# A solve split around a weight rest, a memory norm moved behind two merge levels, and constant products in TensorE's waits

## The chip, the cores and the metric

The kernel runs on the eight cores of one Trainium2 chip. Each core is one copy of the same program on its own input, with no traffic between them. The time is the device time of the slowest core in microseconds (us). Engines are named as in the profile: PE (TensorE products, with its weight loads PEld), DVE (VectorE), ACT (ScalarE), POOL (GpSimd) and SP (the queue that issues all DMAs). All of a core's work is in float32 or in a rounded float32 kind ("fp32r") that PE multiplies faster.

## The reference

One decoder layer on 1024 tokens of width 1024, and a final norm:

```python
def hybrid_layer(x, mem, ...):
    h = rms_norm(x, norm_mix_g)
    z = h @ w_in                                   # 27 column tiles of 128
    o_gla  = gla_mixer(z[..., :N_GLA_COLS], ...)   # gated linear attention, chunks
    o_rwkv = rwkv7_mixer(z[..., N_GLA_COLS:], ...) # recurrence over tokens, 8 heads of 64
    x = x + concatenate([o_gla, o_rwkv]) @ w_out
    x = x + memory_cross_attention(rms_norm(x, norm_mem_x_g),
                                   rms_norm(mem, norm_mem_g), wq, wkv, wo)
    x = x + swiglu_ffn(rms_norm(x, norm_ffn_g), w_gate_up, w_down)
    return x
```

The memory has 256 tokens, and its norm `rms_norm(mem, norm_mem_g)` depends on no token. The recurrence `S_t = S_{t-1} diag(w_t) + (S_{t-1} a_t) b_t^T + v_t k_t^T` is computed by chunks of 128 tokens, and each chunk needs the inverse of a unit triangular 128x128 matrix per head.

## The kernel before

Core n owns 128 output tokens and recomputes the state over all tokens before them. The program has three stages, each closed by a barrier of all engines.

**Projection** (`project_gla`). The normed input and each weight tile are split into a high part (rounded to fp32r) and a low part (the rest), and each product is done as high x high, high x low and low x high (L418). `PLAN` lists the 27 weight tiles in the order of work; the last five are `v2, r2, v3, r3, g_lo0`, number 22 to 26. The tiles `v` are whole (1024 tokens, two halves), the `r` and `g_lo` ones are of 130 tokens only. For tile n, ACT rounds the weights (`round_w`, L442), POOL subtracts (`rest_w`, L558), PE multiplies, DVE takes the result out of PSUM and, with ACT (L549), mixes it with the token before. `round_w(n)` waits for the products of tile n-2, since the high and low parts have two buffers. Between tiles, `between` puts the first pieces of the recurrence on each engine: the keys of chunks 0 and 1. Of chunk 1 these are on ACT the roots of the key norms (L1451), `sigmoids` (L1444, L1446), the exponentials of the decays (L1474 to L1479) and `keep_keys` (L1491); on PE `cumsum` (L1169), which waits for `sigmoids`, and `turn_keys` (L1189), which waits for DVE's `decays` (L1716 to L1720).

**The first solve.** POOL inverts the 16x16 diagonal blocks of chunk 0 (`solve`, 14 steps of a product L1610 and an addition L1613, then a memset L1616), once SP has brought them into its layout (`spread`). It stands in POOL's program between `rest_w(25)` and `rest_w(26)`; `merges` (L1627) follows.

**Recurrence** (`rwkv`). Every engine runs `core(c, prev, after, nxt)` for the eight chunks: Gram products of chunk c+1, the keys of chunk c+2, three merge levels that grow the inverse from 16 to 128 rows (a `join`, ACT's and DVE's copies `turn` and `pt`, then `left`), and the update of the state with chunk c-1. The memory's keys and values are computed in the gaps (`Memory`). In chunk 0 the memory is first normed: ACT squares it and takes the root (`norm_roots`, L859, L861), DVE inverts (`norm_rstd`), ACT scales (`norm_scale`, L870), PE transposes in two parts (`norm_tensor`, L877), DVE applies the gain (`norm_gain`). After the last chunk, `close` finishes the recurrence's output.

**Tail** (`tail`). One token tile goes through the output projection, the cross-attention and the feed-forward part. Its 45 weight units of 1 MB come through a ring of buffers that SP fills (L1939) as soon as DVE has made the low part of the unit that lay there (L2246). ACT rounds each unit (L2163), and PE multiplies (L2052 high parts, L2055 low). Between the weight products stand the transposes (L2065), the scores (L2084), the softmax on ACT and DVE, and the product with the values (L2095).

## Time and profile before

| | us |
|---|---|
| median of 3 runs | 800.77 (799.04 to 806.25) |
| profiled execution | 797.63 |
| its span, slowest core (core 2) | 795.9 |
| core 6 | 795.8 |
| the other six cores | 774.9 to 791.6 |
| PE busy | 693.0 (87%) |
| DVE, ACT, POOL busy | 403.0, 351.2, 198.3 |
| mean granted clock of PE, core 2 | 0.901 |

The span runs from a core's first to its last instruction; the execution lasts 1.7 us longer. A granted clock of 1.00 is 2.4 GHz, 0.50 is 1.2 GHz, and a mean between them mixes the two. Core 2 is in the projection until 303.9 us, in the recurrence until 610 us and in the tail until the end.

### The profile page before, as it was taken

Reading aid. Unit: us, or ns where it says so; the run is one execution under the profiler, and the core shown is the slowest. Engines: PE = TensorE matmul, PEld = TensorE weight load, DVE = VectorE, ACT = ScalarE, POOL = GpSimd, SP = SyncE. Lnnn points to the kernel's source line nnn. Section 1 sums busy time; section 2 is a strip of 40 time slices with the busy share of each in tenths; the row PEclk is TensorE's granted clock in tenths of the full one; section 3 lists DMA queues with packets and bytes.
Section 4 is the critical chain, followed back from the end, with each engine's and each line's share of the span. In section 5 each row is a group of like instructions: output and inputs, shape, how many; then the busy total and the mean of one; then the engine's idle time right before and its main releaser. Section 6 shows DMA issues by size and latency. Waiting matters only on the chain. (4 is left out here: it accounts for less than half of the span.)

```text
span 795.9 us, 14115 instructions; the slowest of 8 cores (774.9 to 795.9 us)
## 1 busy us (share of the span) xinstructions
PE 693.0 (87%) x5986; PEld 589.5 (74%) x5986; DVE 403.0 (51%) x506; ACT 351.2 (44%) x499; POOL 198.3 (25%) x330
## 2 busy tenths in 40 slices
PE   2699999999999966989989898899984686799995
PEld 2588898877778754879778797788873465588884
DVE  2321311134376553565676676743316653679884
ACT  3715121122363527355645564422323442587773
POOL 2832323312124180605072552705000000000000
PEclk9998979999999977568999999998876887899998
DMA  6422111201002106000012003001213990589990
GB/s 194 173 75 80 54 54 54 79 27 54 27 27 85 29 4 219 9 8 12 9 16 107 8 9 117 10 7 19 101 54 104 335 353 1 211 260 329 345 382 30
DMA packets 34080, 80.98 MB, mean 102 GB/s; under 512 B 20433, under 2 KB 21474, under 8 KB 27234
## 3 DMA queue, kind: packets, MB, share of 16 engines
q1 hardware_dynamic: 34018, 80.09, 30.6%
q8 instruction: 47, 0.77, 0.4%
q14 instruction: 15, 0.12, 0.1%
HBM read 78.50 MB, written 1.57 MB: 101 GB/s over the span
## 5 line engine op out<-in xcount | busy, mean ns | idle before, releaser
L418 PE MATMUL banks<-proj_h_hi,proj_w_hi 128*128 128x512 f32 (+2 forms) x344 | 131.2, 381 | 11.7 <-POOL proj_w_lo L558 7.1
L418 PE MATMUL banks<-proj_h_lo,proj_w_hi 128*128 128x512 f32 (+2 forms) x344 | 128.2, 373 | 0.0
L418 PE MATMUL banks<-proj_h_hi,proj_w_lo 128*128 128x512 f32 (+2 forms) x344 | 128.1, 372 | 0.0
L2246 DVE TENSOR_TENSOR tail_w_lo<-ring,tail_w_hi 128x2048 fp32r<-128x2048 f32 x45 | 102.4, 2289 | 29.5 <-ACT tail_w_hi L2163 29.4
L558 POOL TENSOR_TENSOR proj_w_lo<-proj_w,proj_w_hi 128x512 fp32r<-128x512 f32 x54 | 70.6, 1329 | 175.1 <-ACT proj_w_hi L442 174.9
L2163 ACT CAST tail_w_hi<-ring 128x2048 fp32r<-128x2048 f32 x45 | 85.6, 1910 | 35.9 <-PE tail_bank L2055 16.9
L418 PEld LDWEIGHTS banks<-proj_h_hi,proj_w_hi 128*128 128x128 f32 x344 | 68.8, 200 | 23.5 <-issue 7.8
L442 ACT CAST proj_w_hi<-proj_w 128x512 fp32r<-128x512 f32 x54 | 30.8, 618 | 123.9 <-PE banks L418 123.8
L418 PEld LDWEIGHTS banks<-proj_h_hi,proj_w_lo 128*128 128x128 f32 x344 | 68.8, 200 | 10.8
L1610 POOL TENSOR_TENSOR shared<-shared 64x14 f32<-64x14 f32 (+6 forms) x112 | 38.7, 346 | 151.6 <-DMA shared<-raw_blocks 143.5
L418 PEld LDWEIGHTS banks<-proj_h_lo,proj_w_hi 128*128 128x128 f32 x344 | 69.0, 200 | 10.0 <-issue 0.2
L2052 PE MATMUL tail_bank<-tail_w_hi,tail_a_hi 128*128 128x512 f32 (+1 forms) x128 | 51.5, 407 | 15.4 <-ACT tail_w_hi L2163 11.0
L2052 PE MATMUL tail_bank<-tail_w_hi,tail_a_lo 128*128 128x512 f32 (+1 forms) x128 | 50.4, 399 | 0.0
L2052 PEld LDWEIGHTS tail_bank<-tail_w_hi,tail_a_hi 128*128 128x128 f32 x128 | 25.8, 202 | 21.1 <-issue 11.1
L1613 POOL TENSOR_TENSOR shared<-shared 64x14 f32<-64x14 f32 (+6 forms) x112 | 39.2, 350 | 8.8
L722 DVE TENSOR_TENSOR shared<-banks,rstd 128x1024 f32<-128x1024 f32 x7 | 8.6, 1224 | 57.0 <-PE banks L418 57.0
L2055 PE MATMUL tail_bank<-tail_w_lo,tail_a_hi 128*128 128x512 f32 (+1 forms) x128 | 34.0, 392 | 0.0
L1189 PE MATMUL banks<-consts,shared 128*128 128x128 f32 x96 | 19.2, 362 | 14.7 <-DVE shared L1720 14.0
L1627 POOL TENSOR_TENSOR shared<-shared,consts 128x256 f32<-128x256 f32 x32 | 30.1, 969 | 0.0
L2052 PEld LDWEIGHTS tail_bank<-tail_w_hi,tail_a_lo 128*128 128x128 f32 x128 | 26.0, 203 | 4.8
L2055 PEld LDWEIGHTS tail_bank<-tail_w_lo,tail_a_hi 128*128 128x128 f32 x128 | 24.5, 200 | 5.4 <-DVE tail_w_lo L2246 0.4
L401 PE MATMUL banks<-consts,z_rwkv 128*128 128x128 f32 x64 | 13.5, 390 | 16.9 <-DMA z_rwkv<-in_x 15.8
(344 smaller groups left out, 1452.8 us busy)
## 6 DMA issues: line engine op xcount, KB each, us to landing
ring<-in_units SPq DMA_DIRECT2D x53, 1024.0 KB, 10.2
proj_w<-in_w_in SPq DMA_DIRECT2D x27, 512.0 KB, 3.3
z_rwkv<-in_x SPq DMA_DIRECT2D x8, 512.0 KB, 13.0
raw_blocks<-rwkv_gm SPq DMA_DIRECT2D x40, 8.0 KB, 1.6
rwkv_gm<-solved_blocks SPq DMA_DIRECT2D x40, 8.0 KB, 1.7
consts<-in_consts SPq DMA_DIRECT2D x1, 576.0 KB, 3.9
shared<-raw_blocks SPq DMA_DIRECT2D x8, 64.0 KB, 2.1
solved_blocks<-shared SPq DMA_DIRECT2D x8, 64.0 KB, 1.9
```

Of the source, the lines that this page charges most:

```text
L401: mm = nc.tensor.transpose(turn_b[:, c % 2, f, :], tok[:, c, f * P:(f + 1) * P], k.const["ident"])
L418: mm = nc.tensor.matmul(bank[:, u, h, 0:width], a[:, u, kt, :], b[:, kt, cols], start=(kt == 0 and m == 0), stop=(kt == KD - 1 and m == 2))
L442: nc.scalar.copy(w_hi[:, n % 2, ks], w[:, n % RAW, ks]).then_inc(w_rounded, 1)
L558: nc.gpsimd.tensor_tensor(w_lo[:, n % 2, ks], w[:, n % RAW, ks], w_hi[:, n % 2, ks].bitcast(F32), ALU.subtract).then_inc(w_split, 1)
L1189: ins = nc.tensor.transpose(bank[:, n, f * P:(f + 1) * P], x[:, f, :], k.const["ident"])
L1610: tt(product, y[:, above, j:j + 1].to_broadcast(shape), y[:, j:j + 1, after].to_broadcast(shape), ALU.mult).then_inc(t.solving, 1)
L1613: tt(y[:, above, after], y[:, above, after], product, ALU.add).then_inc(t.solving, 1)
L1627: nc.gpsimd.tensor_tensor(t.merge[:, lv, HS[g], :], t.nmat[:, HS[g], :], masks(k.const[f"merge{width}"], 4), ALU.mult).then_inc(t.gram_poo ...
L2052: mm(bank[:, b, 0:width], a[i * per + kt], whi[:, kt, :], start=(i + kt == 0 and a is hi), stop=False)
L2055: ins = mm(bank[:, b, 0:width], hi[i * per + kt], wlo[:, kt, :], start=False, stop=(i == units - 1 and kt == per - 1))
L2163: copy(w_hi[:, (n - first_unit) % SPLIT, :], raw[:, 0, :]).then_inc(w_rounded, 1)
L2246: tt(w_lo[:, u, :], ring.unit(dve, n, UNIT)[:, 0, :], w_hi[:, u, :].bitcast(F32), ALU.subtract).then_inc(w_split, 1)
```

## The change

Five edits.

1. `solve` takes a part of its steps. The first seven steps of the first solve now stand ahead of `rest_w(25)`, the other seven and the memset behind it, then `rest_w(26)`.
2. On ACT `sigmoids(1)` is issued behind tile `r2` instead of behind `v2`.
3. In chunk 0, ACT issues `norm_roots` behind the copies of level 0 and `norm_scale` behind those of level 1; DVE's `norm_rstd` moves to level 1 and its first `norm_gain` behind level 1; PE's transposes move from levels 0 and 2 to level 2 and to behind the last level.
4. PE issues four products of constants (`ident` with 512 columns of constants, float32) behind the last memory product of `close`. Nobody reads their result.
5. In the tail PE issues eleven more of them: two and one around the transposes of x1, one ahead of those of q, three behind the scores, one behind the product with the values, two and one around the transposes of x2.

```diff
@@ projection, ACT
                     elif at == end_of("v2"):
                         keys.key_roots(1)
+                    elif at == end_of("r2"):
                         keys.sigmoids(1)
@@ projection, POOL
-                for n in range(2, n_w - 1):
+                for n in range(2, n_w - 2):
                     rest_w(n)
-                solve(nc, pool, t, 0)
+                solve(nc, pool, t, 0, slice(0, 7))
+                rest_w(n_w - 2)
+                solve(nc, pool, t, 0, slice(7, None))
                 rest_w(n_w - 1)
@@ close, PE
         memory.product(pe, LAST, 1, 1)
+        for _ in range(4):
+            mm(bank[:, 0, :], const["ident"], k.idle, start=True, stop=True)
@@ core, PE
             if lv == 0:
                 if c:
                     memory.product(pe, c - 1, 0, 0)
-                else:
-                    memory.norm_tensor(pe, 0)
@@
                 if c:
                     memory.product(pe, c - 1, 1, 0)
                 else:
-                    memory.norm_tensor(pe, 1)
+                    memory.norm_tensor(pe, 0)
@@
         if c:
             memory.product(pe, c - 1, 1, 1)
+        else:
+            memory.norm_tensor(pe, 1)
@@ core, ACT
-        if c == 0:
-            memory.norm_roots(act)
...
-        if c == 0:
-            memory.norm_scale(act)
@@
             if lv == 0:
                 if c:
                     memory.keep(act, c - 1, 0)
+                else:
+                    memory.norm_roots(act)
@@
             elif lv == 1:
...
+                else:
+                    memory.norm_scale(act)
                 if nxt is not None:
                     keys.keep_v(nxt)
@@ tail, PE
+                def idle(n, b):
+
+                    for _ in range(n):
+                        mm(bank[:, b, :], k.const["ident"], k.idle, start=True, stop=True)
+
                 dve("mix_lo1")
                 for n in range(2):
                     rows_times(f"out{n}", (each(a_hi), each(a_lo)), 4 + n)
+                idle(2, 2)
                 dve("x1_1")
                 turn_rows(lambda f: res[:, f * P:(f + 1) * P], 6, "x1_turn")
+                idle(1, 2)
                 dve("x1_lo1")
...
+                idle(1, 4)
                 act("q0")
...
+                idle(3, 2)
                 dve("probs")
...
+                idle(1, 4)
                 dve("o_lo1")
...
+                idle(2, 6)
                 dve("x2_1")
                 turn_rows(lambda f: res[:, f * P:(f + 1) * P], 4, "x2_turn")
+                idle(1, 6)
                 dve("x2_lo1")
@@ block_kernel
+        k.idle = con[:, 0:HALF]
```

On POOL, in the last third of the solve of chunk 0, the low part of tile 26 stood behind the memset, ahead of `merges`; before:

```order
L1610 TENSOR_TENSOR shared<-shared 64x2x13
L1613 TENSOR_TENSOR shared<-shared 64x2x13
L1610 TENSOR_TENSOR shared<-shared 64x14
L1613 TENSOR_TENSOR shared<-shared 64x14
L1616 MEMSET shared 64x16
L558 TENSOR_TENSOR proj_w_lo<-proj_w,proj_w_hi 128x512 x2
L1627 TENSOR_TENSOR shared<-shared,consts 128x256 x4
```

After the change the middle of the solve reads as follows (line 559 is `rest_w`, 1619 and 1622 are the solve's two lines):

```order
L1619 TENSOR_TENSOR shared<-shared 64x9x6
L1622 TENSOR_TENSOR shared<-shared 64x9x6
L1619 TENSOR_TENSOR shared<-shared 64x8x7
L1622 TENSOR_TENSOR shared<-shared 64x8x7
L559 TENSOR_TENSOR proj_w_lo<-proj_w,proj_w_hi 128x512 x2
L1619 TENSOR_TENSOR shared<-shared 64x7x8
L1622 TENSOR_TENSOR shared<-shared 64x7x8
L1619 TENSOR_TENSOR shared<-shared 64x6x9
```

The low part of tile 25 has moved into the solve; the order behind the last step is unchanged.

On ACT, from the roots of chunk 1's key norms (L1451) to the exponentials of its decays; before:

```order
L1451 ACT_TABLE_LOAD
L1451 ACTIVATE shared<-banks 128x512
L1444 ACT_TABLE_LOAD
L1444 ACTIVATE shared<-shared 128x512
L1446 ACTIVATE shared<-shared 128x512
L442 CAST proj_w_hi<-proj_w 128x512 x2
L549 ACTIVATE proj_diff<-proj_diff,stay 128x128
L1474 ACT_TABLE_LOAD
L1474 ACTIVATE shared<-banks 128x512
```

After, with the roots at line 1456 and the sigmoids at 1449 and 1451:

```order
L1456 ACT_TABLE_LOAD
L1456 ACTIVATE shared<-banks 128x512
L442 CAST proj_w_hi<-proj_w 128x512 x2
L550 ACTIVATE proj_diff<-proj_diff,stay 128x128
L1449 ACT_TABLE_LOAD
L1449 ACTIVATE shared<-shared 128x512
L1451 ACTIVATE shared<-shared 128x512
L1479 ACT_TABLE_LOAD
L1479 ACTIVATE shared<-banks 128x512
```

The rounding of tile 25 and the mixing of tile `r2` have moved ahead of the sigmoids.

On ACT at the start of chunk 0, from the copy of the Gram products to the level copies; before:

```order
L1501 COPY rwkv_nx<-banks 64x2x4x64
L859 ACTIVATE z_rwkv,mem_early_total<-rwkv_gm 128x8x128
L859 ACTIVATE z_rwkv,mem_early_total<-rwkv_abk 128x8x128
L861 ACT_TABLE_LOAD
L861 ACTIVATE mem_early_root<-mem_early_total,eps 128x2
L1451 ACTIVATE shared<-banks 128x512
L870 ACTIVATE rwkv_gm<-rwkv_gm,mem_early_rstd 128x1024
L870 ACTIVATE rwkv_abk<-rwkv_abk,mem_early_rstd 128x1024
L1438 ACT_TABLE_LOAD
L1438 ACTIVATE shared<-z_rwkv 64x128
L1439 COPY shared<-z_rwkv 64x128
L1444 ACT_TABLE_LOAD
```

After, with the level copies at line 1564:

```order
L1443 ACT_TABLE_LOAD
L1443 ACTIVATE shared<-z_rwkv 64x128
L1444 COPY shared<-z_rwkv 64x128
L1449 ACT_TABLE_LOAD
L1449 ACTIVATE shared<-shared 128x512
L1451 ACTIVATE shared<-shared 128x512
L1564 COPY rwkv_qp<-banks 128x128 x2
L862 ACTIVATE z_rwkv,mem_early_total<-rwkv_gm 128x8x128
L862 ACTIVATE z_rwkv,mem_early_total<-rwkv_abk 128x8x128
L864 ACT_TABLE_LOAD
L864 ACTIVATE mem_early_root<-mem_early_total,eps 128x2
L1564 COPY rwkv_qp<-banks 128x128 x2
```

The norm of the memory (L862, L864) has moved from ahead of the lora terms (L1438 before, L1443 now) to behind the copies of level 0, and a table load more is issued.

## Rows read from the trace of the kernel before

**Rows 1.** Part 4 of the page: the chain that ended last, by line
```profile
PE tail_bank L2052 7%; PE tail_bank L2055 3%; PE tail_bank L2124 3%; DMA ring<-in_units 2%; PE tail_bank L2129 1%; ACT tail_w_hi L2163 1%; PE tail_bank L2065 1%; PE tail_bank L2084 1%; PE tail_bank L2095 1%; DVE tail_res L2261 0%; PE tail_bank L2111 0%; DVE tail_a_lo L2251 0%; ACT tail_e L2186 0%; DVE tail_hT L2256 0%; DVE tail_res L2327 0%
```

**Rows 2.** Engines by stretch; us, busy (instructions) of each engine, granted clock, DMA share, GB/s
```profile
295.00:304.00 9.00, 8.02 (x36) 7.42 (x36) 0.65 (x2) 2.16 (x4) 4.05 (x6) 0.51 0.11 16
304.00:312.00 8.00, 5.98 (x106) 4.12 (x106) 3.88 (x7) 5.96 (x10) 0.00 (x0) 1.00 0.80 285
...
317.00:340.00 23.00, 20.97 (x223) 19.03 (x224) 12.45 (x23) 8.13 (x18) 12.08 (x33) 0.50 0.07 13
344.00:352.00 8.00, 6.92 (x103) 5.69 (x98) 6.49 (x10) 4.78 (x6) 0.00 (x0) 0.93 0.01 2
602.50:613.50 11.00, 0.09 (x1) 0.00 (x0) 8.85 (x12) 3.03 (x4) 0.00 (x0) 0.73 0.17 38
...
684.20:690.50 6.30, 1.19 (x9) 0.86 (x8) 5.46 (x7) 3.06 (x5) 0.00 (x0) 0.92 0.90 311
690.50:696.10 5.60, 5.53 (x13) 4.37 (x14) 2.48 (x3) 2.67 (x3) 0.00 (x0) 0.50 0.12 48
696.10:780.00 83.90, 83.90 (x402) 70.40 (x402) 71.79 (x40) 63.93 (x42) 0.00 (x0) 1.00 0.91 313
```

**Rows 3.** TensorE by time, end of the projection; start us, us, [idle before]
```profile
278.96 1.05 PE L1169 MATMUL banks<-cum_w,shared 128*128 128x129 f32 x8
...
295.22 0.45 PE L418 MATMUL banks<-proj_h_hi,proj_w_hi 128*128 128x130 f32 x1 [7.10 <-POOL proj_w_lo L558]
```

**Rows 4.** GpSimd by time, same stretch
```profile
277.81 2.58 POOL L558 TENSOR_TENSOR proj_w_lo<-proj_w,proj_w_hi 128x512 fp32r<-128x512 f32 x2 [5.70 <-ACT proj_w_hi L442]
...
293.76 0.12 POOL L1616 MEMSET shared<- 64x16 f32 x1
```

**Rows 5.** ScalarE by time, end of the projection
```profile
276.60 0.63 ACT L1446 ACTIVATE shared<-shared 128x512 f32<-128x512 f32 x1
...
303.28 0.58 ACT L1491 COPY shared<-banks 128x512 f32<-128x512 f32 x1 [0.35 <-PE banks L1189]
```

**Rows 6.** VectorE by time, same stretch
```profile
278.13 0.23 DVE L743 TENSOR_TENSOR proj_diff<-banks,rstd 128x130 f32<-128x130 f32 x1
...
290.60 0.78 DVE L1720 SCALAR_TENSOR_TENSOR shared<-shared 128x512 f32<-128x512 f32 x1
```

**Rows 7.** ScalarE by time, start of the first chunk
```profile
308.01 1.06 ACT L859 ACTIVATE z_rwkv<-rwkv_gm 128x1024 f32<-128x1024 f32 x1
...
310.57 1.28 ACT L861 ACT_TABLE_LOAD   x1
...
312.68 1.14 ACT L870 ACTIVATE rwkv_gm<-rwkv_gm,mem_early_rstd 128x1024 f32<-128x1024 f32 x1
```

**Rows 8.** TensorE by time, first chunk
```profile
310.17 1.13 PE L1144 MATMUL banks<-shared,consts 128*128 128x512 f32 x2
316.83 0.58 PE L1129 MATMUL banks<-low_loras,shared 64*128 64x128 f32 x1 [5.54 <-ACT shared L1439]
...
320.69 1.97 PE L877 MATMUL banks<-consts,rwkv_gm 128*128 128x128 f32 x8
```

**Rows 9.** TensorE by time, close and tail
```profile
599.59 1.59 PE L1315 MATMUL banks<-shared,consts 128*128 128x512 f32 x2
...
633.00 1.97 PE L2065 MATMUL tail_bank<-consts,tail_res 128*128 128x128 f32 x8 [6.06 <-DVE tail_res L2261]
...
654.78 5.38 PE L2084 MATMUL tail_bank<-mem_kT,tail_qT 128*128 128x256 f32 x16 [0.88 <-DVE tail_qT L2284]
665.12 1.97 PE L2065 MATMUL tail_bank<-consts,tail_e 128*128 128x128 f32 x8 [4.96 <-DVE tail_e L2292]
...
687.15 1.09 PE L2065 MATMUL tail_bank<-consts,tail_res 128*128 128x128 f32 x8 [2.86 <-DVE tail_res L2261]
690.57 0.79 PE L2052 MATMUL tail_bank<-tail_w_hi,tail_a_hi 128*128 128x512 f32 x1 [2.33 <-DVE tail_a_lo L2251]
```

**Rows 10.** Waits of ScalarE and VectorE in total: us, times, longest
```profile
ACT tail_w_hi L2163 <- DMA ring<-in_units: 15.8, 12, 4.4
```

More of the change, by code:

```diff
@@ L1595, in rwkv_scalar, with solve @@
     close(LAST)
-def solve(nc, pool, t, c):
+SOLVE_STEPS = range(BLOCK - 2, 0, -1)
+def solve(nc, pool, t, c, part=slice(0, None)):
     tt, y = nc.gpsimd.tensor_tensor, t.small
-    steps = 2 * (BLOCK - 2) * c
+    some = SOLVE_STEPS[part]
+    steps = 2 * (len(SOLVE_STEPS) * c + SOLVE_STEPS.index(some[0]))
     pool.wait_ge(t.spread, SPREAD * (c + 1))
-    for j in range(BLOCK - 2, 0, -1):
+    for j in some:
         above, after = slice(0, j), slice(j + 1, BLOCK)
@@ L1614, in solve @@
         steps += 2
-    pool.wait_ge(t.solving, steps)
-    nc.gpsimd.memset(y[:, :, :].rearrange("p s t -> p (s t)")[:, 0:BLOCK * BLOCK:BLOCK + 1],
-                     1.0).then_inc(t.gram_pool, 1)
+    if some[-1] == SOLVE_STEPS[-1]:
+        pool.wait_ge(t.solving, steps)
+        nc.gpsimd.memset(y[:, :, :].rearrange("p s t -> p (s t)")[:, 0:BLOCK * BLOCK:BLOCK + 1],
+                         1.0).then_inc(t.gram_pool, 1)
 def merges(nc, pool, k, t, c):
@@ L1793, in core @@
             memory.rest_w(dve, c - 1, 0)
-        else:
-            memory.norm_rstd(dve)
         if nxt is not None:
@@ L1810, in core @@
                 if c == 0:
-                    memory.norm_gain(dve, 0)
+                    memory.norm_rstd(dve)
                 if nxt is not None:
@@ L1832, in core @@
                     memory.add(dve, c - 1, 0)
+                else:
+                    memory.norm_gain(dve, 0)
                 if nxt is not None:
```

## The prediction

> **What bounds the kernel now.** I first read the chain that ended last [rows 1]. It is followed back only into the tail and stays nearly everywhere on PE: weight products, then small pieces of ACT and DVE between them. Then I read the engines by stretches for what the chain doesn't cover, with an eye on PE's pauses and its granted clock [rows 2]. The reader is to see three places. At the end of the projection PE idles 7.10 us for POOL's low part of the last weight tile [rows 3]; the same wait, 7.1 us long, stands in the traces of all eight cores, so that it holds whichever core is slowest. In the first chunk PE runs at 1.2 GHz from 317 to 340 us with 21 of 23 us busy. In the tail it is at 1.2 GHz at the start of the feed-forward part (690.5 to 696.1) and at 2.4 GHz without a pause afterwards until 780. DMA is 91% busy in that last stretch, so it comes close second.
>
> **Edit 1, the split solve, with edit 2, the late sigmoids.** Before, POOL ends the rest of tile 25 at 277.81 + 2.58 = 280.4 and starts the solve, whose memset ends at 293.9 [rows 4]. The rest of tile 26 follows, and PE starts `g_lo0` at 295.22, at 1.2 GHz (granted clock 0.51 from 295 to 304 [rows 2]). ACT's last copy ends at 303.28 + 0.58 = 303.9 [rows 5], and the barrier follows.
>
> After, the first half of the solve can begin when the rest of tile 24 is done. That is 5.70 us of idle time before 277.81, so at 272.1 [rows 4]. Half of 13.4 us is 6.7, then the 2.6 us of tile 25: 281.4, ahead of the end of `v3`, where PE wants it. The second half ends near 288.2.
>
> The sigmoids are not free. They ended at 276.60 + 0.63 = 277.2 [rows 5]; now they stand behind the mixing of `r2`, which waits for DVE's drain ending at 278.13 + 0.23 = 278.4 [rows 6]. Add 0.4 us for the mixing, 1.28 for the table load (the length in [rows 7]) and 1.25 for the two sigmoids: 281.3. PE's `cumsum`, which started at 278.96 without a wait [rows 3], must wait for them, so PE stands 2.4 us in the middle of `v3`. Everything behind it moves by 2.4: DVE's last decay product from 291.4 (290.60 + 0.78 [rows 6]) to 293.8. In exchange POOL is out of the way: `v3` ends near 287.7, ACT rounds tile 26 and POOL makes its first low half by 289.7, before PE is through `r3` at 290.4. `g_lo0` then takes 24 products at 2.4 GHz, 2.7 us, and ends at 293.1. What is late next is DVE: behind 293.8 it drains and mixes `r3` and `g_lo0` (four instructions of 0.3 to 0.4 with two of ACT's 0.4 between them, 2.0 us), then three copies of ACT of 0.58 with PE's last transposes between the second and third, 1.9 us. That gives 297.7 for ACT's last copy, 6.2 us earlier. If the new pause of 2.4 us takes the clock down, some products of `v3` run at half speed; a similar stretch, 690.5 to 696.1, took 5.6 us for work of 2.8 [rows 2]. The two ends are 3.4 and 6.2. Both happen on some cores, and I take 5.
>
> Of the Trainium skill, the page "SBUF — State Buffer", section "SBUF: two separate sides", says that GpSimd and a VectorE instruction with two SBUF inputs hold a shared port in turn, each for its whole instruction. The trace agrees as far as it goes: the 64x14 step took 0.21 us in the solve at 322.9 and 0.67 at 280.4, when VectorE was busy. By that rule the moved half could come out between 5 and 7 us long; both end ahead of `v3`, and the sum stays.
>
> **Edit 3, the memory's norm.** Before, ACT works from 308.01 at squares and root, then 312.68 onwards at two scalings of 1.14 [rows 7], and PE's logits wait until 316.83 [rows 8]. After, the roots of the key norms need PE's sum from 310.17 + 1.0 = 311.2; their table load lies ahead of it, under PE's work. Add 0.6, a load of 1.28, 0.6 for the lora terms: PE starts at 313.9 instead of 316.8, 2.9 us less. In level 0 the transposes of 1.97 us go [rows 8]; they come back in level 2, where the other part stood, and that part lands in a wait for DVE. In return ACT holds the squares, the root and a further table load (twice 1.06 + 0.19 for reading the sum, 1.28, 0.3: 4.1 us) between levels 0 and 1, which at 1.2 GHz is what PE takes for `left` and the next `join` (3.7 us), and the scalings (2.2 us) stand ahead of `keep_v`, for which PE's `cumsum` waits: some 1.4 us. Net 2.9 + 1.9 − 0.4 − 1.4 = 3.0.
>
> Against this stands the clock. Before, the stretch 304 to 312 runs at 2.4 GHz [rows 2], because PE was dense in front of the barrier. After, PE has only scattered transposes from 293.1 to the barrier, and its clock will fall there. Then the first products of the recurrence run at 1.2 GHz: 6.0 us busy would become up to 10 or so, of which some hides behind ACT's copies. Bounds 0 and 4, and I take 2, since that dense run can bring the clock back midway. Edit 3 with this loss: +1, between −1.5 and +4.
>
> The Trainium skill's page "ScalarE: Activation LUTs", section "What ACT_TABLE_LOAD costs", puts a switch of tables at 1.28 us and a drain of 1.38 us. Rows 7 show 1.28 us, and the next instruction of that pair began right behind it. By the page the extra load would cost 1.4 us more and edit 3 would be worth about nothing; the sum goes by the row.
>
> **Edit 4, four products in `close`.** A float32 product of 512 columns is two instructions of the profile; the pair at 599.59 took 1.59 us with the clock changing [rows 9], so I take 0.85 at 2.4 and 1.7 at 1.2 GHz each. Four are 3.4 to 6.8 us, in a stretch of 11 us in which PE is idle while DVE works at the output of the recurrence (602.5 to 613.5) [rows 2]. They hide, and 4 to 7 us of pause remain behind them. Gain 0, loss 0. Without that cover they would cost their 3.4 to 6.8 us.
>
> **Edit 5, eleven products in the tail.** At 2.4 GHz they take 0.85 each, in pauses of 6.06 (two), 4.96 (three) and 2.86 and 2.33 us (two and one) [rows 9]; the single ones ahead of q's transposes and behind the values stand in pauses of 2.4 and 1.4. All fit. At 1.2 GHz the three need 5.1 in 4.96 and the one behind the values 1.7 in 1.40: 0.4 us lost together. What they can bring is clock. Around x2 PE has 1.2 us of work in 6.3 now, and then loses 2.8 us at 1.2 GHz [rows 2]. With the three products it has 3.8 in 6.3, with no pause over 1.5 us; I expect the clock to stay, for 2.5 (between 0 and 2.8, since a core may have lost less). Around x1 a pause of 4.3 us stays and the clock will fall as before. The scores (5.38 us for work of 3.4) and e's transposes (1.97 for 1.08) can gain when the pause next to them gets short enough: 3 us in all, of which I take half. Sum +4, between 0 and 9. It passes through to the end, since SP's loads restart on DVE's splits, which wait for the same PE work and so move with it.
>
> **The sum.** 5 + 1 + 0 + 4 = 10 us off the profiled 797.63, so 787.6 for such an execution. The median of the runs lies 3.1 us above it, and off 800.77 the same 10 give **790.8 us**. A measurement of this kernel tells about 1% from no change, some 8 us; the forecast is just beyond it.
>
> **The rivals.**
> - *DMA takes the tail's gain.* From 696 to 780 the queue is 91% busy, and ACT waits for the ring 12 times, 15.8 us in total [rows 10]. If the ring's rate sets the end, an earlier PE only waits longer, edit 5 brings 0 to 1, and the rest 5 to 6: 795. For it speaks that 91%; against it that PE has no pause in the stretch, so that DMA is not yet ahead.
> - *The clock does more.* If chunk 0, at 0.50 from 317 to 340, recovers because PE's pause ahead of the logits falls from 5.5 to 2.7 us, up to 5 us of its 21 can be saved, and scores and q in the tail run at 2.4 throughout: 16 us, so 785. Against it: chunk 0 now gets ACT's 4.1 us between its levels.
> - *The clock turns against it: slower.* The place is the start of the recurrence. If PE enters it at 1.2 GHz and stays there through chunk 1's Gram products (344 to 352, at 0.93 now), the price is 4 us at 304 to 312, 6 at 344 to 352, and up to 5 in the later chunks, against 3.4 from edits 1 and 2 in their worse case, 3.0 from edit 3 and 0 from edit 5: 8.6 slower, 809. It decides when the low stretch costs more than the projection gives, from 7 us of additional time at 1.2 GHz.
> - *The projection's end gains nothing.* That would be if SP's spread of the blocks landed late: POOL would stand at the wait with tile 25 behind it. The half has some 6 us of room (281.4 against 287.7), and each us beyond costs one. It would leave 5: 796.
>
> **How the numbers follow.** Forecast, 8 to 13 us off: 0.50. DMA rival 0.20, late spread 0.08, a bigger gain 0.17, slower 0.05. The first and the fourth put 0.62 beyond 8 us (a part of the forecast case falls short of it); 0.33 lies within 1%, 0.05 above. The range takes in the DMA rival and most of the bigger gain: 783 to 798. It leaves out the slower case and the ends.
>
> **What the changed kernel's profile would show.** PE's wait for POOL at the last tile is gone; a wait of PE for the sigmoids of about 2.4 us is there; the first instruction of the recurrence comes 3 to 6 us earlier. PE's logits of chunk 0 follow 1.5 us sooner in the stage if the clock is at 1.2 GHz. The clock between x2's transposes and the first gate product stays at 1.00, and the first twelve gate products take 2.7 us. What would make me wrong: ACT waiting far longer for the ring behind 720, or a recurrence that has lengthened by what the projection lost.

## The result, and the profile after

| | before | after |
|---|---|---|
| median, us | 799.9 (798.42 to 806.25, 4 runs) | 788.51 (786.64 to 791.76, 4 runs) |
| profiled execution, us | 797.63 | 789.12 |
| its span, slowest core (core 2 in both) | 795.9 | 787.4 |
| the other cores | 774.9 to 795.8 | 763.6 to 786.9 |

The ratio is 0.9868 with a 95% interval of 0.9834 to 0.9903, so 1.3% faster. The forecast was 790.8, with a range from 783 to 798.

A span depends on more than the change: the first product of `v3` comes between 263.6 and 273.4 us before and between 264.0 and 274.6 after, core by core, although nothing ahead of it was touched. So I split the cores' spans at instructions that both kernels have, read from the timeline of each core, and take the mean of all eight. The close is counted from the last state update to ACT's first rounding for the output projection, where the tail begins.

| stretch, mean of 8 cores, us | before | after | gain |
|---|---|---|---|
| start to first product of `v3` | 267.2 | 268.6 | -1.4 |
| from there to the recurrence's first instruction | 30.7 | 27.8 | 2.9 |
| from there to the first state update (chunk 0) | 68.2 | 66.5 | 1.6 |
| to the seventh state update | 194.7 | 194.2 | 0.4 |
| close | 42.1 | 41.5 | 0.6 |
| tail | 183.7 | 178.1 | 5.6 |

Before rounding the rows add to 9.7 us, the first row's loss included. Nothing that `v3`'s first product waits for differs, so I take that row for the scatter just described. Two other rows scatter too. The 0.6 us of `close` come from one core (37.2 us, the other seven 42.0 to 42.2, as all eight before). Chunk 0 takes 62.0 to 71.3 us on the eight cores before and 63.8 to 68.2 after, so that the 1.6 us of that row are not firm.

**End of the projection.** TensorE by time, core 2, after. It answers to [rows 3]:

```profile
282.47 1.16 PE L1172 MATMUL banks<-cum_w,shared 128*128 128x129 f32 x8 [2.19 <-ACT shared L1451]
...
296.94 1.09 PE L1192 MATMUL banks<-consts,shared 128*128 128x128 f32 x8 [2.55 <-DVE shared L1730]
299.27 1.11 PE L1192 MATMUL banks<-consts,shared 128*128 128x128 f32 x4 [1.23 <-ACT shared L1496]
```

The wait of 7.10 us for POOL is gone, and the new wait for the sigmoids is there with 2.19 us (L1172 is `cumsum`). PE ends `g_lo0` at 294.4, without a pause, and then stands 2.55 us for DVE's last decay product. VectorE and GpSimd in the same stretch, apart; they answer to [rows 6] and [rows 4]:

```profile
291.57 1.91 DVE L749 SCALAR_TENSOR_TENSOR z_rwkv<-proj_raw,params,proj_diff 128x1024 f32<-128x1024 f32 x1 [1.22 <-ACT proj_diff L550]
293.40 1.22 DVE L1726 TENSOR_TENSOR shared<-shared 128x512 f32<-128x512 f32 x1
294.54 1.21 DVE L1727 TENSOR_TENSOR shared<-shared 128x512 f32<-128x512 f32 x1
295.67 1.21 DVE L1730 SCALAR_TENSOR_TENSOR shared<-shared 128x512 f32<-128x512 f32 x1
```

```profile
289.88 2.52 POOL L559 TENSOR_TENSOR proj_w_lo<-proj_w,proj_w_hi 128x512 fp32r<-128x512 f32 x2 [1.69 <-ACT proj_w_hi L442]
292.35 5.12 POOL L1637 TENSOR_TENSOR shared<-shared,consts 128x256 f32<-128x256 f32 x4
```

Read the two together. The decay products took 0.78 us each before, as the one in [rows 6], and take 1.21 now; the four merges ran alone before, and their row there is this one:

```profile
296.27 2.78 POOL L1627 TENSOR_TENSOR shared<-shared,consts 128x256 f32<-128x256 f32 x4
```

They take 5.12 us now. Two engines that used to work one after the other have been brought together, and both are slower.

**Start of the recurrence.** Windows of core 2, after: us, then busy time (instructions) of PE, PEld, DVE, ACT and POOL, then clock, DMA share, GB/s. They answer to [rows 2]:

```profile
288.90:294.40 5.50, 5.49 (x49) 5.33 (x47) 4.06 (x3) 2.30 (x3) 4.53 (x4) 1.00 0.16 24
294.40:301.40 7.00, 2.21 (x12) 1.57 (x12) 3.69 (x8) 2.35 (x5) 3.07 (x3) 0.77 0.02 2
301.40:309.00 7.60, 6.54 (x105) 5.36 (x106) 3.44 (x7) 3.62 (x5) 0.00 (x0) 0.77 0.76 281
309.00:345.00 36.00, 30.24 (x354) 26.14 (x353) 21.73 (x31) 23.83 (x39) 12.91 (x33) 0.62 0.20 66
```

The last tile runs at 2.4 GHz. Then PE has 2.21 us of work in 7.00, and it enters the recurrence at 1.2 GHz on all eight cores (at 2.4 on seven of them before). The clock comes back midway: 0.77 over the first 7.6 us. The logits (L1132) start at 312.50, 11.1 us into the stage, behind a wait of 2.61 us; before, it was 12.6 us and 5.54 [rows 8].

**Tail.** TensorE by time, core 2, after, answering to [rows 9]; L2081 are the new products, two instructions each:

```profile
624.25 1.88 PE L2081 MATMUL tail_bank<-consts 128*128 128x512 f32 x4
629.59 1.97 PE L2075 MATMUL tail_bank<-consts,tail_res 128*128 128x128 f32 x8 [3.46 <-DVE tail_res L2283]
631.35 1.66 PE L2081 MATMUL tail_bank<-consts 128*128 128x512 f32 x2
...
649.25 5.38 PE L2102 MATMUL tail_bank<-mem_kT,tail_qT 128*128 128x256 f32 x16 [0.88 <-DVE tail_qT L2306]
...
659.58 1.68 PE L2075 MATMUL tail_bank<-consts,tail_e 128*128 128x128 f32 x8 [2.38 <-DVE tail_e L2314]
661.09 4.90 PE L2114 MATMUL tail_bank<-tail_pT,mem_v_tok 128*128 128x128 f32 x32
```

The window of the same core around x2, and the one behind it:

```profile
676.00:684.80 8.80, 6.24 (x26) 3.67 (x24) 7.53 (x8) 4.94 (x6) 0.00 (x0) 1.00 0.95 308
684.80:690.40 5.60, 5.55 (x24) 4.61 (x25) 2.96 (x3) 4.56 (x4) 0.00 (x0) 1.00 0.25 72
690.40:774.00 83.60, 83.60 (x402) 70.25 (x401) 73.88 (x41) 62.31 (x41) 0.00 (x0) 1.00 0.88 314
```

The first 5.6 us of the feed-forward part now run at 1.00 with 24 products, where [rows 2] had 0.50 with 13. From x1's transposes to the scores core 2 takes 649.25 - 629.59 = 19.7 us; [rows 9] give 654.78 - 633.00 = 21.8. The scores themselves still take 5.38. ACT's waits for the ring, of which [rows 10] had 15.8 us, are now:

```profile
ACT tail_w_hi L2185 <- DMA ring<-in_units: 11.2, 10, 4.0
```

In the first eight experiments some cores ran the feed-forward part at a granted clock near 0.8, with and without the change's products, and needed 117 to 119 us from x2 on instead of 105 (the cores without this are called undisturbed below), so that those medians lie higher than the kernels' own; the ratios leave out the executions that it slowed most.

### The profile page after: what moved, and what is told of

Its sections match the earlier page's. It is cut to its first block and busy times, and to the rows that moved or that the text cites. A ratio compares the mean times of both kernels' runs of the same rounds, so it can differ in the third digit from the quotient of the medians.

```text
span 787.4 us, 14177 instructions; the slowest of 8 cores (763.6 to 787.4 us)
## 1 busy us (share of the span) xinstructions
PE 701.9 (89%) x6016; PEld 590.3 (75%) x6016; DVE 406.6 (52%) x506; ACT 352.1 (45%) x500; POOL 201.1 (26%) x330
## 5 line engine op out<-in xcount | busy, mean ns | idle before, releaser
L418 PEld LDWEIGHTS banks<-proj_h_lo,proj_w_hi 128*128 128x128 f32 x344 | 68.4, 199 | 10.2 <-issue 0.2
L1619 POOL TENSOR_TENSOR shared<-shared 64x14 f32<-64x14 f32 (+6 forms) x112 | 37.2, 332 | 149.3 <-DMA shared<-raw_blocks 141.2
L2062 PE MATMUL tail_bank<-tail_w_hi,tail_a_hi 128*128 128x512 f32 (+1 forms) x128 | 49.3, 390 | 9.7 <-ACT tail_w_hi L2185 7.5
L2062 PE MATMUL tail_bank<-tail_w_hi,tail_a_lo 128*128 128x512 f32 (+1 forms) x128 | 48.5, 384 | 0.0
L1192 PE MATMUL banks<-consts,shared 128*128 128x128 f32 x96 | 17.9, 340 | 18.3 <-DVE shared L1730 15.9
L1637 POOL TENSOR_TENSOR shared<-shared,consts 128x256 f32<-128x256 f32 x32 | 33.3, 1069 | 0.0
L1192 PEld LDWEIGHTS banks<-consts,shared 128*128 128x128 f32 x96 | 13.1, 170 | 22.5 <-DVE shared L1730 18.1
L2062 PEld LDWEIGHTS tail_bank<-tail_w_hi,tail_a_lo 128*128 128x128 f32 x128 | 24.7, 193 | 4.4
```

The lines of the kernel that those rows point to most:

```text
L418: mm = nc.tensor.matmul(bank[:, u, h, 0:width], a[:, u, kt, :], b[:, kt, cols], start=(kt == 0 and m == 0), stop=(kt == KD - 1 and m == 2))
L1192: ins = nc.tensor.transpose(bank[:, n, f * P:(f + 1) * P], x[:, f, :], k.const["ident"])
L1619: tt(product, y[:, above, j:j + 1].to_broadcast(shape), y[:, j:j + 1, after].to_broadcast(shape), ALU.mult).then_inc(t.solving, 1)
L1637: nc.gpsimd.tensor_tensor(t.merge[:, lv, HS[g], :], t.nmat[:, HS[g], :], masks(k.const[f"merge{width}"], 4), ALU.mult).then_inc(t.gram_poo ...
L2062: mm(bank[:, b, 0:width], a[i * per + kt], whi[:, kt, :], start=(i + kt == 0 and a is hi), stop=False)
```

## The experiments

Twelve kernels ran, the changed one a second time among them. All ratios are to the kernel before, run beside each on the same chip. I compare stretches of the profiled executions first.

**Edit 2 undone.**

```diff
                         keys.key_roots(1)
-                    elif at == end_of("r2"):
                         keys.sigmoids(1)
```

> The changed kernel with edit 2 undone: ACT's sigmoids of chunk 1 stand behind tile v2 again, the split solve stays. From the first product of v3 to the first instruction of the recurrence the kernel before takes 30.4 to 30.9 us, the changed one 26.8 on three cores and 28.4 on five. Theory: the sigmoids' new place costs a wait of PE of 2.2 us in v3, on five cores 1.7 us of clock behind it, and the overlap of DVE's decay products with GpSimd's merges. Then this kernel takes 22.4 to 24 us in that stretch (PE waits about 1.2 us for the low part of tile 26), 3 to 5 less, and about 785 us in all. Rival: GpSimd is the bound either way, since the rounding of tile 25 comes later and pushes the second half of the solve; the stretch stays at 26.8 to 28.4 and the time at 788.5.

Ratio 0.9888 (0.9832 to 0.9943). From `v3`'s first product to the recurrence all eight cores need 24.8 to 24.9 us, against 27.8 on the mean after and 30.7 before. That is 3.0 us less, at the lower end of the 3 to 5 expected, and the length lies above the 22.4 to 24 expected. PE has no wait in `v3` (12.1 us on every core, as before), and no core loses clock there. GpSimd was not the bound, and the rival falls for the stretch. The time does not show the gain: 785 was expected, a ratio of 0.981, and the measured one is no better than the changed kernel's 0.9868. What is left of the stretch shows the collision again, the low part of tile 26 with 3.50 us instead of 2.52, and DVE's three products with 1.76, 1.22 and 1.21. POOL and DVE, core 4 of this kernel, apart:

```profile
280.90 3.50 POOL L558 TENSOR_TENSOR proj_w_lo<-proj_w,proj_w_hi 128x512 fp32r<-128x512 f32 x2
```

```profile
283.19 1.76 DVE L1725 TENSOR_TENSOR shared<-shared 128x512 f32<-128x512 f32 x1
```

**The merges held back**, in the changed kernel.

```diff
                 rest_w(n_w - 1)
+                pool.wait_ge(t.prep_dve, at(PREP_DVE, "decayed", 1))
                 merges(nc, pool, k, t, 0)
```

> The changed kernel with one more wait: GpSimd starts the four merges of chunk 0 only when DVE's decay products of chunk 1 are done. In the changed kernel the merges take 5.12 us (2.78 before) and run beside three DVE products of 1.21 us (0.78 before) and a mixing of 1.91 (1.30 before). Theory: the two engines slow each other down there; held back, the three products take 0.78 each again and the merges 2.8, and the stretch from v3's first product to the recurrence falls by 1.3 (the products alone; the mixing runs beside the low part of tile 26) to 1.9 us, from 26.8 or 28.4; time about 787. Rival: the products are slow for another reason; lengths and stretch stay, and the time is 788.5.

Ratio 0.9808 (0.9735 to 0.9881), from two executions only, so that the time alone does not set it apart from the changed kernel. VectorE by time and GpSimd by time, core 4 of this kernel, apart:

```profile
285.78 1.91 DVE L750 SCALAR_TENSOR_TENSOR z_rwkv<-proj_raw,params,proj_diff 128x1024 f32<-128x1024 f32 x1 [1.22 <-ACT proj_diff L550]
287.61 0.68 DVE L1727 TENSOR_TENSOR shared<-shared 128x512 f32<-128x512 f32 x1
288.21 0.68 DVE L1728 TENSOR_TENSOR shared<-shared 128x512 f32<-128x512 f32 x1
288.81 0.68 DVE L1731 SCALAR_TENSOR_TENSOR shared<-shared 128x512 f32<-128x512 f32 x1
```

```profile
289.57 2.95 POOL L1638 TENSOR_TENSOR shared<-shared,consts 128x256 f32<-128x256 f32 x4 [2.97 <-DVE shared L1731]
```

One wait more and both engines are quicker: 0.68 us for a product instead of 1.21, 2.95 for the merges instead of 5.12. The mixing ahead of them (1.91) still runs beside the low part of tile 26 and stays long. The stretch falls to 24.8 to 25.3 us on four cores and 26.8 to 26.9 on the others, from 26.8 and 28.4: 1.6 to 2.1 less, as the first theory had it (1.3 to 1.9). That it is the other engine that slows DVE's products is shown, since only the order of the two was changed.

**Edits 1 and 2 alone**, in the kernel before (the diff of the change for the projection, nothing else).

> The kernel before with edits 1 and 2 alone. Theory: the stretch from v3's first product to the recurrence is as in the changed kernel, 26.8 to 28.5 us instead of 30.7, so about 3 us less, and chunk 0 loses 1 to 2 of them because it begins at 1.2 GHz; 797 to 799 us against 799.9. Rival (the prediction's term): edits 1 and 2 bring 5, the rest being lost elsewhere; about 795. Second rival: chunk 0 gives back all; 800.

Ratio 0.9954 (0.9902 to 1.0005), 3.7 us with an uncertainty as large. The stretch is that of the changed kernel: 26.8 to 26.9 us on three cores, 28.4 to 28.5 on five. The logits come 14.3 us behind PE's first instruction of the recurrence, 13.1 before: 1.2 us of clock is given back there. The prediction's 5 is not reached in the stretch; the time alone cannot exclude it.

**Edit 5 alone**, in the kernel before.

> The kernel before with edit 5 alone, the eleven products in the tail. Theory: the tail gains as it does in the changed kernel, 2.6 us between x2's transposes and the first gate product's 36th successor, 2.0 between x1's transposes and q's, 0.8 around e and the values, 0.4 in x2's transposes: 5.6 in all, so 794.3. Rival: part of the tail's gain in the changed kernel comes from the state in which edit 4 and the recurrence hand over to it; then 2 to 3 are missing, and the time is 797.

Ratio 0.9918 (0.9856 to 0.998), 6.6 us (1.6 to 11.6). The tail takes 178.2 us on the mean, as in the changed kernel and 5.5 less than before. So the tail's gain is edit 5's, whole, and owes nothing to the stages ahead.

This kernel's chunk 0 is that of the kernel before, word for word, and takes 66.5 us on the mean, where the kernel before took 68.2. Four of its cores have a granted clock of 0.91 to 1.00 in the last 18 to 20 us of it and need 62.3 to 63.6 us in all; the other four have 0.57 to 0.62 in their last 26 to 28 us and need 69.1 to 71.6. So a mean of this stretch is uncertain by 1 to 2 us.

**Both: sigmoids back and merges held.**

```diff
-                    elif at == end_of("r2"):
                         keys.sigmoids(1)
@@
+                pool.wait_ge(t.prep_dve, at(PREP_DVE, "decayed", 1))
                 merges(nc, pool, k, t, 0)
```

> The changed kernel with both: sigmoids back behind v2, and GpSimd's merges of chunk 0 held until DVE's decay products of chunk 1 are done. From v3's first product to the recurrence: 26.8 or 28.4 us in the changed kernel, 24.9 with the sigmoids back alone, 24.8 or 26.8 with the hold alone. If the two gains add where DVE is the last, 1.5 us of the decay products (1.76 + 1.22 + 1.21 now against 3 times 0.7) come off 24.9: 23.2 to 23.6, and 4 to 5 us off the changed kernel's time, 784. Rival: PE, slowed by the low part of tile 26 (3.50 us with the sigmoids back), is the last by then, and the stretch stays above 24.3.

The median was 798.61 us beside 809.49 of the kernel before, without an interval, so that the 784 expected was not tested. The stretch is 22.9 to 23.7 us, 23.4 on the mean. The gains add, and the rival falls; before it was 30.7.

**Edit 4 undone.**

```diff
-        for _ in range(4):
-            mm(bank[:, 0, :], const["ident"], k.idle, start=True, stop=True)
```

> The changed kernel without edit 4's four products. Theory: they lie in a pause of PE and change nothing that lasts; from the last state update to the tail's first rounding 42.1 us as with them, the tail up to the transposes of x1 20 to 23 as now, time 788.5. Rival: they keep the clock for the tail's first weight products; then the stretch from the tail's start to x1's transposes (21.0 us on the mean of the cores) grows by 1 to 2.

Ratio 0.9912 (0.986 to 0.9963). From the last state update to the tail's start 41.6 us on the mean, 41.5 with the products; from there to the transposes of x1 21.2 against 21.0. PE's idle time there grows from 8.2 to 11.7 us and nothing else changes. Edit 4 is worth nothing that shows in these stretches, and costs nothing; the rival falls.

**Edit 5 cut down to x2's three products.**

```diff
-                idle(2, 2)
                 dve("x1_1")
@@
-                idle(1, 2)
                 dve("x1_lo1")
@@
-                idle(1, 4)
                 act("q0")
@@
-                idle(3, 2)
                 dve("probs")
@@
-                idle(1, 4)
                 dve("o_lo1")
```

> The changed kernel with only the three tail products around x2's transposes; the eight at x1, q, e and the values are left out. Theory: the gain between x2's transposes and the gate (27.3 to 24.7 us) is theirs alone and stays; the 2.0 us between x1's transposes and q's (18.0 to 16.0) belong to the product right behind x1's transposes and go, as do 0.6 of the values. Time 2.5 above the changed kernel, 791. Rival: the q weights profit from the clock that the tail's own dense products give; 16.0 stays, and the time is 788.5 to 789.

Ratio 0.9876 (0.9711 to 1.0041), too wide to say anything of the time. On the four undisturbed cores it is 24.7 to 24.8 us from the end of x2's transposes to the first product with the hidden rows (L2146 after, L2124 before), as in the changed kernel (27.3 before), so this gain is the three products' own. From the end of x1's transposes to those of q 18.0 us against 16.0; the tail as a whole 180.6 against 178.1. The other eight products bring 2.5 us, of which 2.0 lie behind x1. Which of the three products around x1 does it was not separated.

**More products** at x1 and behind the scores.

```diff
-                idle(2, 2)
+                idle(5, 2)
                 dve("x1_1")
@@
-                idle(3, 2)
+                idle(5, 2)
                 dve("probs")
```

> The changed kernel with five products instead of two ahead of x1's transposes and five instead of three behind the scores. They would fill pauses of PE that are left (3.46 us at x1, 2.38 ahead of e). If the clock follows from PE's pauses, x1's transposes take 1.1 us on all cores (2.0 on four now), those of e 1.1 instead of 1.75 on the mean, the values 4.1 instead of 4.5: 1.5 us less, 787. Rival: on cores at 1.2 GHz five products need more than the pause (about 0.9 to 1.7 us each) and push the transposes back: 0.5 to 3 us more, 790.

The median was 799.07 us beside 809.49, without an interval. TensorE by time, core 2 of this kernel, one of its undisturbed ones:

```profile
604.38 4.45 PE L2081 MATMUL tail_bank<-consts 128*128 128x512 f32 x10
608.67 1.04 PE L2075 MATMUL tail_bank<-consts,tail_res 128*128 128x128 f32 x8
609.55 1.02 PE L2081 MATMUL tail_bank<-consts 128*128 128x512 f32 x2
...
636.23 1.09 PE L2075 MATMUL tail_bank<-consts,tail_e 128*128 128x128 f32 x8 [0.66 <-DVE tail_e L2314]
637.55 3.84 PE L2114 MATMUL tail_bank<-tail_pT,mem_v_tok 128*128 128x128 f32 x32 [0.24 <-ACT tail_pT L2212]
```

The pauses are filled, x1's transposes take 1.04 us and e's 1.09, the values 3.84 instead of 4.90. On the four undisturbed cores the tail takes 176.7 us against 178.1. The rival's price shows too: up to the start of x1's transposes those cores need 21.6 us instead of 21.0. Net 1.4, which is no more than two executions of the same kernel can differ by (the changed one's tail takes 178.1 and, in the run that follows, 179.5 us); the next kernel but one repeats it with 176.8.

**The changed kernel again**, beside the next three.

> The changed kernel once more, word for word, so that the other kernels of this call have it beside them on the same chip. Its ratio to the kernel before was 0.9868; 0.985 to 0.991 here.

786.22 us beside 799.41; ratio 0.984 (0.9815 to 0.9864), a little below the 0.985 to 0.991 expected. On all eight cores the stretch from `v3` to the recurrence is now the long one, 28.4 to 28.5 us. From the end of x1's transposes to q's it is 15.8 to 16.6 us on six cores and 17.9 on two, as without the products: two of them ahead of x1's transposes and one behind do not hold that gain on every core.

**The combined kernel**: sigmoids back, merges held, more products (the three diffs above together).

> The changed kernel with the sigmoids back behind v2, GpSimd's merges of chunk 0 held behind DVE's decay products, five products instead of two ahead of x1's transposes and five instead of three behind the scores. Theory: the stretch from v3's first product to the recurrence falls from 27.7 us (mean) to 23.4, the tail from 178.2 to 176.7 on undisturbed cores: 5.8 us less, so about 0.7% below the changed kernel and 0.979 of the kernel before. Rival: what the projection gives is lost in chunk 0, which starts earlier against the same DMA and at the same low clock; then only 1.5 us remain, 0.985 of before.

781.38 us; ratio 0.9768 (0.9741 to 0.9795), which doesn't overlap with that of the changed kernel. From `v3` to the recurrence 23.4 to 23.7 us, 28.4 to 28.5 in the changed kernel beside it; chunk 0 66.4 against 66.5; tail 176.8 against 179.5, with 15.9 us from x1's transposes to q's on all eight cores. This is the version that beats both, 4.8 us below the changed kernel and 18 below the one before. In the profiled executions the mean of the eight spans falls from 777.1 to 768.5 us; the slowest core, which the time is taken from, scatters more than this mean. In chunk 0 four of its cores take 13.3 us to the logits and the other four 10.4 to 10.7: on the four slow ones PE is at 1.2 GHz throughout. On the mean the logits come 0.6 us later in the stage than in the changed kernel beside it (12.0 and 11.3), but by the first state update nothing of that is left, so the rival, by which chunk 0 takes back what the projection gives, falls.

**The same with three products ahead of the logits** of chunk 0.

```diff
     def logits(self, c):
+        if c == len(EARLY):
+            for _ in range(3):
+                mm(bank[:, 7, :], k.const["ident"], k.idle, start=True, stop=True)
         self.act_prep(c, "loras")
```

> The combined kernel with three more products of constants ahead of the lora logits of chunk 0, where PE waits 2.6 us for ACT and the clock then falls to 1.2 GHz for 24 to 27 us. If that pause is what takes the clock, chunk 0's levels run at 2.4 GHz and the stretch from the recurrence's start to the first state update falls from 66.8 us by 3 to 8. Rival: the levels' small products keep the clock low whatever stands in front; the stretch stays, or grows by up to 1 us, where the three products (2.6 us at 2.4 GHz, up to 5 at 1.2) outlast the wait.

782.19 us; ratio 0.978 (0.9754 to 0.9806), no different from the combined kernel. TensorE by time, core 5 of this kernel, then core 6 of the combined one:

```profile
303.03 1.12 PE L1363 MATMUL banks<-shared 64*64 64x32 f32 x32
305.29 1.12 PE L1397 MATMUL banks<-rwkv_qp 64*64 64x32 f32 x32 [1.14 <-ACT rwkv_qp L1567]
306.43 1.12 PE L1363 MATMUL banks<-shared 64*64 64x32 f32 x32
307.48 0.66 PE L1168 MATMUL banks<-consts,z_rwkv 128*128 128x128 f32 x4
309.51 1.12 PE L1397 MATMUL banks<-rwkv_qp 64*64 64x32 f32 x32 [1.37 <-ACT rwkv_qp L1567]
312.26 1.01 PE L1175 MATMUL banks<-cum_w,shared 128*128 128x129 f32 x3 [1.62 <-ACT rwkv_tok_v L1472]
```

```profile
304.98 1.92 PE L1360 MATMUL banks<-shared 64*64 64x32 f32 x32
307.23 1.92 PE L1394 MATMUL banks<-rwkv_qp 64*64 64x32 f32 x32 [0.34 <-ACT rwkv_qp L1564]
308.96 1.90 PE L1360 MATMUL banks<-shared 64*64 64x32 f32 x32
310.79 1.11 PE L1165 MATMUL banks<-consts,z_rwkv 128*128 128x128 f32 x4
311.83 1.92 PE L1394 MATMUL banks<-rwkv_qp 64*64 64x32 f32 x32
314.18 2.09 PE L1172 MATMUL banks<-cum_w,shared 128*128 128x129 f32 x8 [0.43 <-ACT rwkv_tok_v L1469]
```

The first half of the theory holds: the pause ahead of the logits did take the clock, and with it filled the levels' products take 1.12 us instead of 1.92 on this core, the logits 1.2 instead of 2.1. The second half fails. In the first levels the time saved turns into waits of 1.14, 1.37 and 1.62 us for ACT, which works without a pause for 8.3 us there in both kernels; it is ACT that sets the pace, and from the first join (303.03 and 304.98) to the `cumsum` behind it (312.26 and 314.18) both take 9.2 us. On the mean of the cores the start up to level 1's join is 1.9 us shorter (16.4 against 18.3), and from there to the first state update it is 1.9 longer (50.0 against 48.1), 66.4 in all in both kernels. What gives back those 1.9 us was not separated; on core 5 PE's next logits, 40 us on, take 2.0 us again, the length they have at 1.2 GHz.

**Edit 3 alone**, in the kernel before (the diff of the change for the norm, nothing else).

> The kernel before with edit 3 alone. The changed kernel against the one with edits 1 and 2 alone shows 3.4 us less ahead of the logits (14.3 to 10.9 us from the recurrence's start), 1.5 less in level 0 and 2.3 more behind it. Theory: with the recurrence starting at 2.4 GHz, as before, the logits come at about 9.7 us (13.1 before), level 0 1.5 earlier, 2.3 are given back: 68.2 us from the start to the first state update become 65.5, and the time falls by 2.5 to 797. Rival: the prediction's term without its clock loss, 3.0. Second rival: ACT's 4.1 us of norm between the levels cost all of it, and the time stays at 800.

794.14 us; ratio 0.9936 (0.991 to 0.9962), 5.1 us (3.0 to 7.2). From PE's first instruction of the recurrence to the logits it is 9.6 us (13.1 before), through level 0's join 2.3 (3.7 before), and behind it 49.9 (49.0 before). With the 2.3 us that are the same in both this makes 64.1 instead of 68.2 us in all; 65.5 was expected. Core 0, the windows up to the logits, over them, and on to the first state update:

```profile
298.70:308.30 9.60, 5.97 (x106) 4.12 (x106) 5.72 (x9) 5.98 (x9) 0.00 (x0) 0.97 0.75 216
308.30:312.60 4.30, 3.92 (x48) 3.57 (x48) 2.31 (x5) 2.70 (x6) 0.00 (x0) 0.50 0.98 385
312.60:361.10 48.50, 45.53 (x554) 39.85 (x554) 26.63 (x41) 26.66 (x46) 22.49 (x66) 0.66 0.10 21
```

Here the recurrence starts at 2.4 GHz (0.97). Against the 68.2 us of the kernel before edit 3 is worth 4.1 us by itself, but against the 66.5 of the kernel with edit 5 alone, whose chunk 0 is the same, only 2.4. The earlier logits and the shorter level 0 are firmer (5.0 us together on the mean); what is given back behind them, 0.9 to 2.9 us, is where the scatter lies. The rival of 3.0 cannot be told from the theory.

## Why the prediction came out where it did

The forecast of 10 us off the profile stands against 8.5 on the profiled core and 9.7 on the mean of the cores. Two of its terms missed, edits 1 and 2 by 2.1 us and edit 5 by 1.6 the other way, and the misses nearly cancelled. That the sum came so close is in part luck.

| term | forecast | measured, mean of the cores |
|---|---|---|
| edits 1 and 2 | 5 (3.4 to 6.2) | 2.9 |
| edit 3 | 3.0 | 2.4 to 4.1 alone |
| clock at the recurrence's start | -2 (0 to -4) | about -2.4 (chunk 0 64.1 us with edit 3 alone, 66.5 in the change) |
| edit 4 | 0 | 0 |
| edit 5 | 4 (0 to 9) | 5.6 |

**Edits 1 and 2: the step that failed** is "That gives 297.7 for ACT's last copy". Up to the last product all was right: PE ended `g_lo0` 19.8 us behind `v3`'s first product on core 2, 19.7 by the forecast (293.1 less 273.4), and the wait for the sigmoids was 2.19 where 2.4 stood. But "DVE's last decay product 293.8" took for granted that its products would keep their 0.78 us. The last one ended at 295.67 + 1.21 = 296.9, with `v3` 1.2 us later than before, so 1.9 us late by the forecast's own clock. The working had looked for DVE only against the moved half of the solve, and had left out what follows the solve on POOL: the low part of tile 26 and the merges come 5 us earlier as well, and land on DVE's mixing and decay products. Holding the merges back gave 1.6 to 2.1 us of it back. The Trainium skill's page "SBUF — State Buffer", section "SBUF: two separate sides", names the mechanism: GpSimd and a VectorE instruction with two SBUF inputs take the shared port in turn. The rows agree: 1.21 us beside the merges, 0.68 with them out of the way. By that rule, applied to everything on POOL's queue, the forecast for this stretch would have been some 2 us less; this is an estimate from the rows, three products at 0.43 us more and the mixing at 0.61 more (1.91 against 1.30 before).

The other loss is clock. The pause of 2.2 us in `v3` took the clock down on five cores of eight, for 1.6 us (`v3` took 16.1 us there and 14.5 on the other three), and on all eight in the repetition; the working had this as its lower end, with 2.8 us. On core 2, where it did not happen, the stretch gained 4.0, on the five about 2.3. So edit 2 is a loss: with it undone, the stretch is 3.0 us shorter.

**Edit 3** was right in kind, and its size of 3.0 us lies within what was measured. The logits' pause fell to 2.61 us (2.7 had been the estimate), level 0's join became 1.5 us shorter, where the 1.97 of the transposes had been counted, and behind it 0.9 to 2.9 us came back, where 1.8 stood. Alone it gains 2.4 to 4.1 where 3.0 stood. The Trainium skill's page "ScalarE: Activation LUTs", section "What ACT_TABLE_LOAD costs", adds a drain of 1.38 us to a switch of tables; in ACT's rows of this case the next instruction begins 1.30 us behind the load's start (272.43 and 273.73 after), and no such drain is seen. The term did not shrink to nothing.

**The clock at the recurrence's start** fell to 1.2 GHz on every core, as forecast, and came back midway. In the combined kernel, whose projection ends earlier, it did not come back ahead of the logits on four cores.

**Edit 5: the steps at x2** held: the clock stays at 1.00, the first twelve gate products take 2.85 us (2.7 forecast), and the path from x2's transposes to the first product with the hidden rows is 2.6 us shorter on the mean (27.3 to 24.7; 2.5 forecast). **"Around x1 a pause of 4.3 us stays and the clock will fall as before"** was wrong in what follows from it: the pause stayed (3.46 us), yet 2.0 us were gained between x1's transposes and q's, that is in q's first weight products, for which the forecast's sum had put in nothing. These are the first two of them on core 2, before and then after:

```profile
637.13 0.79 PE L2052 MATMUL tail_bank<-tail_w_hi,tail_a_hi 128*128 128x512 f32 x1 [2.16 <-DVE tail_a_lo L2251]
637.72 0.63 PE L2052 MATMUL tail_bank<-tail_w_hi,tail_a_lo 128*128 128x512 f32 x1
```

```profile
633.72 0.50 PE L2062 MATMUL tail_bank<-tail_w_hi,tail_a_hi 128*128 128x512 f32 x1 [0.70 <-DVE tail_a_lo L2273]
634.05 0.40 PE L2062 MATMUL tail_bank<-tail_w_hi,tail_a_lo 128*128 128x512 f32 x1
```

**"The scores can gain"** was wrong too: 4.52 us on the mean before and after. The values gained 0.7, the transposes of x2 0.4, those of e 0.1.

**The rivals.** *DMA takes the tail's gain* falls: what follows the first product with the hidden rows takes 80.6 us on the mean before and 80.7 after, so the gain ahead of it arrives in full, and ACT's waits for the ring are hardly longer (9.8 us on the mean of the cores before, 10.2 after). *The projection's end gains nothing* falls: the first half of the solve began right behind the low part of tile 24. *The clock does more* did not come: the pause fell to 2.61 us, and for the ten us behind it PE was still at 1.2 GHz on all eight cores; and with the pause filled ACT takes over in the first levels. *The clock turns against it* was right about the place and wrong about the size.

Left open: which of the three products at x1 brings the 2.0 us, what decides the clock in the last 20 to 28 us of chunk 0, on which its length hangs by up to 9 us, and why the first product of `v3` comes up to 11 us earlier on one core than on another.

## What to carry to other kernels

When a piece of work is moved earlier on GpSimd, follow everything that stands behind it on that queue and ask which VectorE work it lands on; a wait that keeps the two apart can be worth more than the move. Products of constants paid most here where a pause of TensorE lies directly ahead of dense weight products (2.6 us at x2, 2.0 at x1) and little around the softmax. In `close` they did nothing, and where another engine sets the pace, in chunk 0's first levels, the higher clock only turned into waits. When cores start a stage 11 us apart, judge an edit by the stretch between two instructions that stay, not by the span, and see first how far that stretch scatters where nothing was changed: 68.2 and 66.5 us for the same chunk 0.

## What the runs showed of the hardware that I had not expected

- VectorE and GpSimd cost each other nearly a factor of two in this pair of instructions, which both read SBUF tiles: 1.21 us against 0.68 for a 128x512 product, 5.12 against 2.95 for four merges of 128x256.
- The same kernel on eight cores can run a stretch at either clock: in the combined kernel four cores ran the first 13.3 us of the recurrence at 1.2 GHz, on the others, which needed 10.4 to 10.7, the clock came back on the way.
